# Off-diagonal products of a block inversion: two quarter-array matmuls against one zero-padded full-array matmul

## The edit

From level 2 on, a Y product no longer takes two matmuls in quarters of the array. GpSimd makes `rw_cross`, 128x128 weights for each of the 16 tiles, that hold the two 64x64 blocks off the diagonal and zeros elsewhere (four multiplications of 128x512 elements with a column of ones and zeros). One matmul with 128 rows and 128 columns of weights and 64 moving columns makes both halves of Y. Level 1 is as it was. TensorE waits for GpSimd once, ahead of level 2; the scaling of `rw_AR` on GpSimd comes after the new work. `rw_cross` takes the place of rows of `uT` that are no longer read.

```diff
--- before.py
+++ after.py
@@ -2353,6 +2353,7 @@
         rw_g = carve(B0 + 12288, 2, SEQ)
         rw_y = carve(B0 + 12800, 2, SEQ)
         rw_T, rw_TT = carve(0, 16, HD), carve(2048, 16, HD)
+        rw_cross = carve(4 * SEQ, 8, P), carve(12 * SEQ, 8, P)
         xT = place("xT_free", plan["xT_hi"], [P, KC, SEQ])
         rw_Y = xT[:].rearrange("p k n -> p (k n)")[:, 0:16 * HD].rearrange("p (i n) -> p i n", i=16)
         rw_BK = carve(B0 + 6144, 2048).rearrange("p (d t w n) -> p d t w n", d=4, t=TILES, w=2)
@@ -2997,10 +2998,16 @@
                         pe.wait_ge(rw_masked, 8 * l + 4 * (dd + 1))
                     else:
                         pe.wait_ge(rw_Tn, 18 * l + 4 * (lv - 2) + 2 * dd + 1)
-                    for order in (((0, 0), (1, 1)), ((0, 1), (1, 0))):
+                    if lv == 2 and dd == 0:
+                        pe.wait_ge(rw_pool, 3 * l + 2)
+                    for a in range(2 if not first else 0):
+                        for j in range(4):
+                            last = pe.matmul(psum[:, 2 * dd + a, j * HD:(j + 1) * HD], rw_cross[dd][:, 4 * a + j, :],
+                                             rw_T[:, 8 * dd + 4 * a + j, 0:HD], start=True, stop=True)
+                    for order in (((0, 0), (1, 1)), ((0, 1), (1, 0))) if first else ():
                         for j in range(4):
                             for a, o in order:
-                                last = one(half(1 - o), (4 if first else 0) + 2 * dd + a, rw_mb, rw_T, half(o), dd, a, j)
+                                last = one(half(1 - o), 4 + 2 * dd + a, rw_mb, rw_T, half(o), dd, a, j)
                     last.then_inc(rw_Yr, 1)
                 for dd in range(2):
                     pe.wait_ge(rw_Yc, 10 * l + 2 * (lv - 1) + dd + 1)
@@ -3018,7 +3025,7 @@
             for lv in range(1, 6):
                 level(lv)
             pe.wait_ge(rw_Tn, 18 * (l + 1))
-            pe.wait_ge(rw_pool, 2 * l + 2)
+            pe.wait_ge(rw_pool, 3 * l + 3)
 
             def v_of(t, c, a):
                 return rw_v[:, t, c * P + a * HD:c * P + (a + 1) * HD]
@@ -3288,7 +3295,7 @@
             def banks(b, lv, low, at=0):
                 return blocks(psum[:, b:b + 2, at:at + SEQ], lv, low)
 
-            v.wait_ge(rw_pool, 2 * l + 1)
+            v.wait_ge(rw_pool, 3 * l + 1)
             for dd in range(2):
                 v.wait_ge(rw_N, 2 * l + dd + 1)
                 v.copy_predicated(couple(rw_T, dd, 0, dd == 0), lower(0, dd == 0), banks(2 * dd, 0, dd == 0))
@@ -3395,6 +3402,12 @@
                 pool.wait_ge(ml_scores, MIX_HEADS * l + 1)
                 pool.tensor_copy(rw_T, eye)
                 pool.tensor_copy(rw_TT, eye).then_inc(rw_pool, 1)
+                for dd in range(2):
+                    pool.wait_ge(rw_masked, 8 * l + 4 * (dd + 1))
+                    for o in range(2):
+                        own = T["ones_head"][:, o * HD:o * HD + 1].unsqueeze(1).broadcast_to([P, 8, HD])
+                        last = pool.tensor_tensor(rw_cross[dd][:, :, half(1 - o)], rw_mb[:, tiles_of(dd), 0:HD], own, ALU.mult)
+                last.then_inc(rw_pool, 1)
                 pool.wait_ge(rw_mats, 4 * (l + 1))
                 pool.wait_ge(rw_built, 3 * (l + 1))
                 for dp in range(4):
```

## The program it belongs to

```python
def rwkv7_mixer(...):
    ...
    for wd, ad, w0, w2, a0, a2, rev in (forward, backward):
        w_log = -jax.nn.softplus(-(w0 + jnp.tanh(wd) @ w2)) - 0.5
        decay = jnp.exp(-jnp.exp(w_log.astype(jnp.float32)))
        a = jax.nn.sigmoid(a0 + ad @ a2)
        k_dir = heads(k * (1.0 + (a - 1.0) * k_a))
        y = y + rwkv7_scan(rh, k_dir, vh, kk, heads(a), heads(decay), rev)
    ...
```

## The kernel as it stood

| what | before |
|---|---|
| time, median of 3 runs | 2004.7 us (2002.12 to 2004.8) |
| profiled execution: its time | 2003.11 us |
| profiled execution: span in the trace | 2001.5 us |
| TensorE matmul busy (PE) | 1949.2 us, 97%, 14534 instructions |
| TensorE weight load busy (PEld) | 1677.1 us, 84%, 14534 instructions |
| VectorE busy | 1414.9 us, 71% |
| ScalarE busy | 1014.6 us, 51% |
| GpSimd busy | 36.9 us, 2%, 58 instructions |
| share of the chain that ended last | PE 82%, DVE 8%, ACT 6% |
| line 2992 on that chain | 2% of the span |
| line 2992, matmul records | 640 + 640 + 512 of 64x64 weights, both layers |
| instruction DMA queue q8 | 94 packets, 1.54 MB |

### One profiled run, no edit

How to read it: one execution, slowest core, us unless ns; L and a number is a source line. 1 busy time by engine, 2 the same in 40 slices (tenths; PEclk the granted TensorE clock), 3 DMA queues, 4 the chain that set the end, 5 groups by cost and what they waited for, 6 DMA issues and landing times.

```text
span 2001.5 us, 35061 instructions
## 1 busy us (share of the span) xinstructions
PE 1949.2 (97%) x14534; PEld 1677.1 (84%) x14534; DVE 1414.9 (71%) x2010; ACT 1014.6 (51%) x1177; POOL 36.9 (2%) x58
## 2 busy tenths in 40 slices
PE   9999999999999999999999989999999999989998
PEld 7999987777896777788889878888888899778887
DVE  5555556787887678877874876777777756857776
ACT  4444446566675767644452625444544443535443
POOL 1000000000000000000000000000000000100000
PEclk9999999999999999999999999999999999999999
DMA  8445524788333679645554113555455554105552
GB/s 285 168 156 176 195 88 183 258 315 341 122 106 105 261 274 362 257 161 188 188 191 176 64 66 120 185 186 185 173 189 189 189 190 148 65 4 177 186 187 111
DMA packets 42076, 358.80 MB, mean 179 GB/s; under 512 B 4832, under 2 KB 4976, under 8 KB 8161
## 3 DMA queue, kind: packets, MB, share of 16 engines
q1 hardware_dynamic: 38720, 341.83, 46.2%
q0 software_dynamic: 3232, 15.19, 2.4%
HBM read 355.88 MB, written 1.12 MB: 178 GB/s over the span
## 4 chain that ended last, share of the span: by engine, by line
PE 82%; DVE 8%; ACT 6%; DMA 1%; issue 1%; DVEq 1%; ACTq 0%; SPq 0%
PE psum L482 16%; PE psum L483 15%; PE psum L484 15%; PE psum L943 14%; PE psum L945 7%; DVE ring_lo L496 2%; PE psum L2992 2%; ACT ring_hi L490 1%; PE psum L770 1%; PE psum L1772 1%; DVE ring_lo L1177 1%; PE psum L1785 1%; ACT ring_hi L1172 1%; PE psum L1800 1%; PE psum L1415 1%
## 5 line engine op out<-in xcount | busy, mean ns | idle before, releaser
L943 PE MATMUL psum<-xT_both,ring_hi 128*128 128x512 f32 x1344 | 475.2, 395 | 1.6 <-DVE xT_both L553 1.6
L496 DVE TENSOR_TENSOR ring_lo<-ring,ring_hi 128x3072 fp32r<-128x3072 f32 (+1 forms) x118 | 391.8, 3320 | 77.8 <-ACT ring_hi L490 77.2
L945 PE MATMUL psum<-xT_both,ring_lo 128*128 128x256 f32 x1344 | 377.6, 281 | 0.0
L490 ACT CAST ring_hi<-ring 128x3072 fp32r<-128x3072 f32 (+1 forms) x118 | 321.0, 2722 | 75.5 <-DMA ring<-mix_w 73.4
L943 PEld LDWEIGHTS psum<-xT_both,ring_hi 128*128 128x128 f32 x1344 | 252.4, 188 | 60.2 <-issue 2.5
L484 PE MATMUL psum<-xT_both,ring_lo 128*128 128x256 f32 x960 | 269.7, 281 | 0.0
L945 PEld LDWEIGHTS psum<-xT_both,ring_lo 128*128 128x128 f32 x1344 | 254.5, 189 | 3.1
L1177 DVE TENSOR_TENSOR ring_lo<-ring,ring_hi 128x2048 fp32r<-128x2048 f32 x86 | 195.7, 2288 | 46.4 <-ACT ring_hi L1172 46.4
L995 ACT COPY scratch<-psum 128x512 f32<-128x512 f32 x84 | 49.3, 587 | 275.2 <-PE psum L945 275.0
L484 PEld LDWEIGHTS psum<-xT_both,ring_lo 128*128 128x128 f32 x960 | 180.3, 188 | 0.0
L1172 ACT CAST ring_hi<-ring 128x2048 fp32r<-128x2048 f32 x86 | 162.5, 1905 | 14.4 <-DMA ring<-moe_w 14.4
(11 more groups left out here) (499 smaller groups left out, 3759.8 us busy)
## 6 DMA issues: line engine op xcount, KB each, us to landing
ring<-ff_w SPq DMA_DIRECT2D x88, 1536.0 KB, 6.5
ring<-moe_w SPq DMA_DIRECT2D x94, 1024.0 KB, 6.7
ring<-mix_w SPq DMA_DIRECT2D x20, 1536.0 KB, 6.6
ring<-dil_qk SPq DMA_DIRECT2D x23, 1024.0 KB, 4.8
ring<-proj_w SPq DMA_DIRECT2D x16, 1024.0 KB, 4.8
ring<-dil_v SPq DMA_DIRECT2D x8, 1536.0 KB, 6.5
ring<-sb_w SPq DMA_DIRECT2D x8, 1536.0 KB, 7.6
scratch<-rel_dram POOLq DMA_DIRECT2D x16, 384.0 KB, 4.3
```

What stands on the lines that cost most here:

```text
L490: nc.scalar.copy(ring_hi[:, s, 0:floats], ring[:, s, 0:floats]).then_inc(high_ready, 1)
L496: nc.vector.tensor_tensor(ring_lo[:, s, 0:floats], ring[:, s, 0:floats], ring_hi[:, s, 0:floats].bitcast(F32), ALU.subtract).then_inc(low_ ...
L943: nc.tensor.matmul(psum[:, bank, :].rearrange("p (w n) -> p w n", w=2), ring_hi[:, s, cols], xT_both[:, :, k, :], start=(k == 0), stop=False)
L945: last = nc.tensor.matmul(psum[:, bank, 0:SEQ], ring_lo[:, s, cols], xT_hi[:, k, :], start=False, stop=(k == KC - 1))
```

## Forecast, written ahead of the run

The prediction took TensorE to bound the inversion. Dearer full-array Y blocks, +12 us, less issue waits given back, -6.5 us, made about +5 us: 2009.5 us, range 2003 to 2016.

## Timing with the edit

New time over old: 1.0023, so close to no change.

The changed kernel takes 2010.73 us against 2005.47 us before (medians of 20 runs each); the ratio is 1.0023, 95% interval 1.0017 to 1.0029. So it is slower by about 0.23%, some 5 us. The profiled execution's span is 2006.8 us against 2001.5.

The account below looks back on a forecast made before the run.

Parts of the forecast that it names:

- TensorE is the limit there: In the inversion: TensorE bounds it, other engines' copies are hidden; only sizeable idle is issue waits, 4.9 us in layer two.
- The price of a new block: Y blocks from level 2: 16 full-array records at 0.105 us cost 1.7 us, 0.75 more; 16 blocks add 12 us.
- The idle time that pays for it: TensorE's issue waits in both inversions, taken as 9.8 us: two thirds should go, giving back 6.5 us.
- the sum for the inversions: Both inversions: +12 us for the new blocks less 6.5 us of issue waits, about +5 us.
- two reasons: Why issue waits should go: the stream loses half of these blocks' instructions, and TensorE spends longer on those left.
- no wait for its new work, or a short one: Ahead of level 2: GpSimd's four products would end near 1752 us, just as level 2 starts.
- The way it could have been faster: Inversion limited by instruction supply throughout: 1536 instead of 1792 instructions save 3.7 us a layer, 1997 us; faster: chance 0.13.

## Looking back

### Why the prediction was right

**The measured cause.** The change adds about 5 us because a block of Y products over the full array costs 1.79 us where the quarter-array block cost 0.94 us, 13.6 us over 16 blocks, of which the two inversions grow by only 4.1 us: the rest went into idle time that TensorE had before. The price of the new record is the loading of its 128 weight columns. At the full clock, halving the moving columns to 32 left the block at 1.78 us; halving the weight columns to 64, over the same 128 rows, brought it to 0.94 us and the kernel to 1999.8 us.

**TensorE is the limit there: right.** The forecast took TensorE as what bounds the inversion. In the changed kernel it is busy 31.05 of 32.20 us in the second layer's inversion, and the copies of the other engines stay hidden.

**The price of a new block: right in kind, a little low in size.** The forecast took 105 ns a record, from full-array records with a single moving column that started 101 ns apart in the trace before, on the ground that these show a weight load with nothing to hide it behind. A record measured 112 ns, 0.85 us more a block instead of 0.75, and 13.6 us in place of 12. In the Trainium skill, the page "TensorE: Matmul & The Clock Gate", section "LDWEIGHTS (loading the stationary operand)", says that the load time goes with the number of columns and not with the rows, and puts it at columns / 1.2 ns, by estimate 107 ns for 128 columns and 53 for 64. The runs here agree, with 112 and 59 ns a record, the load included.

**Why zeros did not pay.** The old form used two of the array's quarters side by side, so its 32 records of 64 columns took 29 ns each. The new form halves the records, but each loads twice the columns, half of their entries zeros, and at 112 ns it takes almost four times as long. The number of instructions was what the change cut; that gave idle time back, as told below, but it did not lower what the block cost.

**The idle time that pays for it: right, and under-sized.** The forecast took the waits on "issue" as 4.9 us in each layer and put back two thirds of these 9.8 us, 6.5 us. The waits on "issue" in the inversion's products were 4.2 and 4.9 us before, 9.1 together, and all of them are gone. The two errors, 1.6 us too little cost and 2.6 us too little return, go against each other, so that the sum for the inversions (+5.5 by the forecast, +4.1 measured) came out closer than its terms, which is luck.

**What makes the waits go.** The forecast named two reasons, fewer instructions and longer work. Each alone removes most of the waits. Longer work: with the old instructions, as many as before, but 128 moving columns in each Y product (1.75 us a block), the waits fell from 9.1 to 2.5 us; TensorE's busy time in the inversions grew by 10.5 us, the inversions by 3.8 us, and the kernel took 2010.12 us. Fewer instructions: with the new products cut to 64 weight columns, a block cost 0.94 us as before and TensorE was busy as long as before (49.3 us against 48.7), but the waits fell to 2.3 us, the inversions were 6.3 us shorter, and the kernel took 1999.8 us. The change has both: 13.3 us more busy time, no wait left, 4.1 us of growth. That the waits are the supply of instructions is the reading that fits: before, the only transfers in the inversion are packets of the instruction queue, 16 KB each and 3.4 to 4.6 us apart; the waits lie 254 or 255 TensorE records apart, and each ends 1.2 to 1.7 us after such a packet has landed. The Trainium skill, page "Runtime: NRT & Kernel Launch", section "Instruction fetch mechanics", says that instructions come in blocks of 16 KiB, 256 of them, at a cost that is mostly hidden; the size agrees with the trace (92 packets, 1.51 MB after), and so does the distance between the waits, while 9.1 us of waits before were not hidden. No run changed the supply itself, so this link is read from the timing and not shown by an experiment.

**GpSimd: right.** The forecast expected no wait for its new work, or a short one. GpSimd finished the weights at 1755.38 us, and TensorE could not begin level 2 before VectorE's copy ended at 1755.88. GpSimd's work and the wait alone, with the old products, left the kernel as it was (2006.18 against 2005.25 us, ratio 1.0, interval 0.999 to 1.001).

**The way it could have been faster: outweighed.** If the supply limited the inversion throughout, the forecast said, a seventh fewer instructions would shorten it by 3.7 us a layer. This was nearer than the outcome looks: with 64 weight columns, the same seventh fewer instructions and a block at its old 0.94 us, the inversions were 2.8 and 3.4 us shorter than before. In the change the price of the block outweighed it: TensorE itself became the limit, idle for 2.3 of 64.3 us, and the inversions grew.

**What is left open.** The profiled span grew by 5.3 us, the inversions by 4.1. The remaining 1.2 us lie mostly between the two inversions (548.33 us against 546.94), but the kernel with GpSimd's part alone has 548.21 us there at an unchanged median, so a single trace cannot give this piece to the change. That the medians, 5.3 us apart, come so near to the forecast's sum of 5.5 us rests in part on this piece, which the forecast did not have, and so on luck.

### What to carry to other kernels

Price a small float32 matmul by its weight columns as well as by its moving ones: where the moving side is shorter, padding weights with zeros to fill the array trades two loads side by side for one of twice the length. Fewer instructions can still pay where TensorE waits for nothing but "issue": here they were worth some 6 us as long as a block kept its price, and they did not pay for one that cost nearly twice as much. A block's price is best read from the spacing of what consumes its results, and the nearest record with hardly any moving column shows the bare load. Before adding up a slower piece, look for idle time on the same engine that it would fill: here two thirds of the added work vanished in it, and an engine that was 97% busy over the whole span was 80% busy in the stretch that matters.

### What the runs showed of the hardware that was not expected

With 32 moving columns in each full-array Y product, TensorE's row of matmuls shows no gap (busy 6.00 of 6.00 us in the stretch before), and the granted clock still fell from 1.00 to 0.50 during both inversions, 1.2 GHz in place of 2.4; a block went from 1.78 to 3.42 us and the kernel to 2030.13 us, 19 us above the changed kernel, though it does less. In the changed kernel, with 64 moving columns, the clock stayed at 1.00. So the clock fell here with no idle time of TensorE in the stretch before it; why it fell is not shown.
